# Hybrid mixer: the order of VectorE's work around the inverse root of the keys and the scaled r rows

### Which function is being tuned?

```python
r, k, v, wd, ad, gd = jnp.split(pc, [...], axis=-1)         # pc: projection, mixed with its shift by mu
w_log = -jax.nn.softplus(-(w0 + jnp.tanh(wd) @ w_up)) - 0.5
decay = jnp.exp(-jnp.exp(w_log))
a = jax.nn.sigmoid(a0 + ad @ a_up)
kk = heads(k * k_k)
kk = kk / jnp.maximum(jnp.sqrt(jnp.sum(kk * kk, axis=-1, keepdims=True)), 1e-12)   # the inverse root
k = k * (1.0 + (a - 1.0) * k_a)                                                   # KP
o = rwkv7_recurrence(rh, heads(decay), kh, vh, -kk, kk * ah)
o = layer_norm(o, ...)
o = o + jnp.sum(rh * kh * r_k, axis=-1, keepdims=True) * vh                       # the bonus
```

### What does the change do?

In VectorE's program for each layer, the copy of the squared keys' sums and the inverse root (with the weight split of `ahead(c0 + 4)`) stand ahead of the two steps that make KP. The product RH stands directly behind the shifted r, and the instructions that make RBI behind it; the wait for RBI's semaphore moves down to the evictions of KR. The tile CMR, which holds the shifted r, is laid over UU, no longer over RH, so that RBI can read it when RH has been written.

```diff
-        WT, CMR, RBI, ZT, SCV = SGW, RH, GB, GC, PCV[:, 0:2, 0:S]
+        WT, CMR, RBI, ZT, SCV = SGW, UU, GB, GC, PCV[:, 0:2, 0:S]
...
                 V_.tensor_tensor(flat_(PPV), flat_(CB), flat_(SGW_), ALU.subtract).then_inc(s["pc_ready"], 1)
+                ahead(c0 + 4)
+                dve.wait_ge(s["kk_mm"], 3 * l + 1)
+                link(V_.tensor_copy(NX, BANK[5][:, 0:8]))
+                rsqrt(KKR, NX, NT, eps=1e-24, floor=True, done="kk_in")
                 dve.wait_ge(s["up_ready"], 3 * l + 2)
                 for i in R(2):
                     last = V_.tensor_scalar(KP[:, i, :], AV[:, i, :], 1.0, col(f"rk_k_a{l}", i), ALU.subtract, ALU.mult)
                 link(last)
                 link(V_.scalar_tensor_tensor(flat_(KP), flat_(KP), 1.0, flat_(CMK), ALU.add, ALU.mult))
-                ahead(c0 + 4)
-                dve.wait_ge(s["kk_mm"], 3 * l + 1)
-                link(V_.tensor_copy(NX, BANK[5][:, 0:8]))
-                rsqrt(KKR, NX, NT, eps=1e-24, floor=True, done="kk_in")
                 ahead(c0 + 5)
...
                 link(shifted(CMR, PCV[:, 0:2, :], 0, 2))
+                dve.wait_ge(s["pexp_ready"], 3 * l + 3)
+                V_.tensor_tensor(flat_(RH), flat_(CMR), flat_(PP), ALU.mult).then_inc(s["row_in"], 1)
                 for i in R(2):
                     last = V_.scalar_tensor_tensor(RBI[:, i, :], CMR[:, i, :], col(f"rk_r_k{l}", i), KP[:, i, :],
                                                    ALU.mult, ALU.mult)
                 last.then_inc(s["kk_in"], 1)
-                dve.wait_ge(s["kk_in"], 2 * l + 2)
-                dve.wait_ge(s["pexp_ready"], 3 * l + 3)
-                V_.tensor_tensor(flat_(RH), flat_(CMR), flat_(PP), ALU.mult).then_inc(s["row_in"], 1)
                 ahead(c0 + 9)
                 pair(BR, UPPER64, 4)
+                dve.wait_ge(s["kk_in"], 2 * l + 2)
                 pair(KR, UPPER64, 6)
```

### What does the profiler show before the change?

How to read it: one execution, slowest core, us unless ns; L and a number is a source line. 1 busy time by engine, 2 the same in 40 slices (tenths; PEclk the granted TensorE clock), 3 DMA queues, 4 the chain that set the end, 5 groups by cost and what they waited for, 6 DMA issues and landing times.

```text
span 2707.3 us, 40704 instructions
## 1 busy us (share of the span) xinstructions
PE 2571.3 (95%) x15296; PEld 2261.5 (84%) x15296; DVE 1919.0 (71%) x2609; ACT 1465.5 (54%) x1870; POOL 63.1 (2%) x137
## 2 busy tenths in 40 slices
PE   8999999699999999999999899889899899898998
PEld 8689987588888888888888799888899899787997
DVE  5555565489899989998998755687655655787554
ACT  4553353377777777777777633522533533523433
POOL 7000000000000000000000000000000000000000
PEclk9899999799999999999999899988999999989999
DMA  6255543199999999999999865422555456313553
GB/s 194 85 157 186 179 133 120 62 347 364 348 354 366 355 353 351 369 351 354 360 363 365 257 187 186 140 71 79 171 185 184 154 186 186 109 55 102 173 184 101
DMA packets 481893, 597.23 MB, mean 221 GB/s; under 512 B 21882, under 2 KB 313154, under 8 KB 481760
## 3 DMA queue, kind: packets, MB, share of 16 engines
q1 hardware_dynamic: 478048, 589.47, 64.5%
q0 software_dynamic: 3712, 6.00, 0.8%
HBM read 594.35 MB, written 1.05 MB: 220 GB/s over the span
## 4 chain that ended last, share of the span: by engine, by line
PE 88%; DVE 8%; ACT 2%; issue 1%; DMA 0%; DVEq 0%; SPq 0%; ACTq 0%
PE bank L600 23%; PE bank L757 23%; PE bank L783 11%; PE bank L612 11%; PE bank L584 5%; PE bank L581 2%; PE bank L815 2%; PE bank L1312 1%; DVE arena L2596 1%; PE bank L873 1%; PE bank L768 1%; DVE wlo_ring L1914 1%; PE bank L1047 1%; PE bank L704 1%; PE bank L1128 1%
## 5 line engine op out<-in xcount | busy, mean ns | idle before, releaser
L1914 DVE TENSOR_TENSOR wlo_ring<-raw_ring,whi_ring 128x1024 fp32r<-128x1024 f32 (+1 forms) x1122 | 1319.7, 1221 | 136.7 <-ACT whi_ring L1360 128.5
L1360 ACT CAST whi_ring<-raw_ring 128x1024 fp32r<-128x1024 f32 (+1 forms) x1122 | 1140.6, 1053 | 206.1 <-DMA raw_ring<-in_od_exp_w_dram 152.4
L600 PE MATMUL bank<-xhi,whi_ring 128*128 128x256 f32 x1760 | 499.6, 284 | 0.4 <-DVE xlo L1971 0.4
L600 PE MATMUL bank<-xhi,wlo_ring 128*128 128x256 f32 x1760 | 499.1, 284 | 0.0
L600 PE MATMUL bank<-xlo,whi_ring 128*128 128x256 f32 x1760 | 499.0, 284 | 0.0
L600 PEld LDWEIGHTS bank<-xhi,whi_ring 128*128 128x128 f32 x1760 | 338.0, 192 | 4.7 <-issue 0.7
L600 PEld LDWEIGHTS bank<-xlo,whi_ring 128*128 128x128 f32 x1760 | 338.0, 192 | 3.9
L600 PEld LDWEIGHTS bank<-xhi,wlo_ring 128*128 128x128 f32 x1760 | 338.0, 192 | 0.0
L1989 DVE TENSOR_TENSOR hid<-sil,bank 128x256 f32<-128x256 f32 x110 | 46.4, 422 | 402.1 <-ACT sil L1411 402.1
L1411 ACT ACTIVATE sil<-bank 128x256 f32<-128x256 f32 x110 | 42.3, 385 | 500.0 <-PE bank L600 500.0
L757 PE MATMUL bank<-whi_ring,xg0hi 128*128 128x512 f32 x448 | 180.5, 403 | 1.1 <-issue 1.1
(11 more groups left out here) (502 smaller groups left out, 3858.3 us busy)
## 6 DMA issues: line engine op xcount, KB each, us to landing
raw_ring<-in_od_exp_w_dram SPq DMA_DIRECT2D x672, 512.0 KB, 5.4
raw_ring<-in_ffn_w_gate_dram SPq DMA_DIRECT2D x88, 512.0 KB, 3.9
raw_ring<-in_ffn_w_up_dram SPq DMA_DIRECT2D x88, 512.0 KB, 5.4
raw_ring<-in_ffn_w_down_dram SPq DMA_DIRECT2D x88, 512.0 KB, 5.3
raw_ring<-in_ev_ffn_w_dram SPq DMA_DIRECT2D x66, 512.0 KB, 5.2
raw_ring<-in_w_in_dram SPq DMA_DIRECT2D x42, 512.0 KB, 4.0
raw_ring<-in_od_w_in_dram SPq DMA_DIRECT2D x24, 512.0 KB, 3.9
raw_ring<-in_ev_w_in_dram SPq DMA_DIRECT2D x20, 512.0 KB, 5.2
```

The costliest lines, as they stand in the source:

```text
L600: last = mm(BANK[qb][:, half * S:half * S + n], w[:, kt, :], x, start=(kt == 0 and a == 0), stop=(kt == KT - 1 and a == 2))
L1360: nc.scalar.copy(WHI[:, slot, 0:n], RAW[:, slot, 0:n]).then_inc(s["hi_ready"], 1)
L1914: V_.tensor_tensor(WLO[:, slot, 0:n], RAW[:, slot, 0:n], WHI[:, slot, 0:n].bitcast(F32), ALU.subtract)\
```

### How long did it take before?

| what | value |
|---|---|
| median of 3 executions | 2709.63 us (2705.88 to 2712.53) |
| the profiled execution | 2709.04 us, span 2707.3 us |
| TensorE matmul busy | 2571.3 us, 95% of the span |
| VectorE busy | 1919.0 us, 71% |
| ScalarE busy | 1465.5 us, 54% |
| chain that ended last, by engine | TensorE 88%, VectorE 8%, ScalarE 2% |
| TensorE busy, 1756 to 1764 us / granted clock | 5.35 of 8.00 us / 1.00 |
| TensorE busy, 1764 to 1783 us / granted clock | 18.67 of 19.00 us / 0.91 |
| TensorE busy, 1783 to 1793 us / granted clock | 5.03 of 10.00 us / 0.75 |

### Did it help?

Run time stayed within half a per cent, down by 0.26%.

| | kernel before | after the change |
|---|---|---|
| median, executions side by side | 2707.88 us (2697.58 to 2715.0, 15) | 2699.06 us (2692.3 to 2702.89, 15) |
| the profiled execution's span | 2707.3 us | 2697.6 us |
| TensorE matmul busy | 2571.3 us | 2564.7 us |
| VectorE busy | 1919.0 us | 1920.4 us |

The ratio is 0.9974, 95% interval 0.9963 to 0.9984, which is 7.0 us (4.3 to 10.0) of 2707.88. The two medians lie 8.8 us apart; this document goes by the ratio, which has an interval. In the repeat of the whole change further down, one of its 12 executions took 5107.43 us and is left out of the ratio.

The account below looks back on a forecast made before the run. Where the change acts, TensorE's waits on VectorE were taken to set the end: 2.6 us (root ahead of KP) plus 0.6 (RH ahead of bonus rows) plus 0.4 (clock), so 2709.6 - 3.6 = 2706.0 us, range 2701.5 to 2710.5.

### Why the prediction fell short

Some names first. TensorE stands still twice in each of two layers: before it spreads the inverse root of the keys over the rows, which 48 projection matmuls (units 5 and 6) follow, and before it makes the products BR and KR from RH, the scaled r rows. KP are the mixed keys and the bonus rows are r and KP multiplied; VectorE made each of them just ahead of what TensorE waited for.

The prediction said: the 2.6 and 3.8 us in which TensorE stands still end on VectorE, so what stands just ahead of them is on the path. **Right.** Running KP twice made the kernel 6.0 us slower, and each half of the change alone shortened the stretch that it acts on: the root moved alone by 1.4 us, RH moved alone by 0.9 us a layer.

It said: taking KP from in front of the inverse root gives 1.3 us a layer and VectorE's slack hides KP behind it. **Right.** From VectorE's scan to its eviction of the last unit ahead of RH (unit 8) the kernel before took 25.37 us in an execution with full clock, and 24.0 us with the root first: 1.38 us in each layer, 2.8 us in all. The work behind KP was not late; TensorE went through without a gap.

It said: the bonus rows leave RH's path, but TensorE's 0.9 us head start ends at the weight split that stands ahead of BR's first eviction, so the gain is 0 in the first layer and 0.6 us in the second. **This term was mis-sized, and here the prediction failed: 0.6 us was counted, 1.9 us was measured.** It took the trace's VectorE wait of none and 0.63 us for a property of the two layers. It is a property of the execution: it depends on how early the granted clock falls to 1.2 GHz behind the 3.8 us pause. In the first trace, first layer, the clock fell 1.5 us after BR's first matmul, when the first eviction had begun. The kernel before, traced again, had 0.50 granted from the first matmul, and VectorE idle 1.03 us at that eviction in both layers.

Over the ten layers traced with RH behind the bonus rows, the stretch from unit 8's eviction to the first masking took 9.44 to 10.36 us, 10.04 us as a mean. Over the six traced with RH first it took 9.11 or 9.12 us every time. The part is worth 0.93 us a layer, 1.9 us in all, three times the forecast. Some 0.33 us of the 0.93 was there even where the clock fell too late to delay the first eviction (9.44 against 9.11 us in the first trace), where the prediction had 0; the other 0.60 us is put down to VectorE waiting for slowed products, 0.63 and 1.03 us in the rows where it shows.

The mechanism is that the products of BR now start 0.9 us earlier and run beneath VectorE's bonus rows and split. In the ten layers with the 3.8 us pause the clock fell at most 1.5 us behind the start of the first product, and before it in four; in the six with the 2.9 us pause it fell 0.9 to 2.2 us behind that start. In three of those six BR's 16 products were done at full clock, in 1.71 us; in the other three they took 2.02 to 2.38 us and still nobody waited. Whether products slow from their first matmul would be hidden in full no run shows.

It said: the shorter pause may spare low clock, counted at 0.4 us in all. **The mechanism is real; the size was too small.** In the traces here the clock fell during the spread or the units behind it in none of eight layers with a pause of 1.3 us, in two of six with 2.6 us, and in two of two with 4.0 us. The two of six were the two layers of one execution out of three, so they are less than six separate draws. Each fall cost 1.5 us. Two of six at 1.5 us is 0.5 us a layer, 1.0 us in all, as an estimate from few executions. A gain of that size fits the run in which TensorE's pause was filled with 11 matmuls of no use and VectorE left alone: it showed no difference (ratio 0.9998, 0.9988 to 1.0007).

The main cause of the outcome is therefore the order of VectorE's work: 1.38 us (root ahead of KP) and 0.93 us (RH ahead of the bonus rows) off the path in each of two layers, 4.6 us, and about 1.0 us of low clock that follows the long pause in some executions. That makes 5.6 us. Of the 4.6 us, 3.4 would be there at full clock (1.38 and 0.33 us a layer), close to the 3.2 us forecast for the order; the other 1.2 us is waiting for products that the low clock slowed. So what the prediction missed is in the main what the clock costs in these two places: 2.2 us by these traces, where it counted 0.4. The two comparisons of the whole change measured 7.0 us (4.3 to 10.0) and 7.3 us (3.8 to 11.1), which hold the 5.6; whether the 1.4 to 1.7 us between are chance or low clock elsewhere stays open. The mean granted clocks of the second comparison (0.9661 before, 0.9680 changed, about 1.5 us for each 0.001) put 2.9 us on the clock in all, as an estimate, which would leave 0.7 us for places outside the two stretches. The single parts agree too: root alone 4.1 us (1.4 to 6.8) for 3.8 us by these terms, RH alone a ratio of 0.9994 (0.9984 to 1.0004), 1.6 us, for 1.9.

The 9.7 us between the first two profiled spans must not be read as the gain. Their mixer stretches differ by 3.23 and 3.74 us. Some 2.8 us more lie later in the second layer, where the same TensorE instructions, from the last level's products to the small state products, took 33.9 us before and 31.1 us after. This is the clock of the one execution and not the change: from the same start to the sums that TensorE makes for the convolution branch (L1261), the kernel before took 41.7 and 41.6 us in the two layers of its first trace and 38.8 us in both of its second, and the changed kernel 41.8 and 38.8 us, then 40.3 us in both.

The forecast range was also set around a median of three executions, 2709.63 us. With 15 the kernel before stood at 2707.88 us, and it scatters from 2697.58 to 2715.0 us. With that centre the same forecast would have been 2704.3 us, and a range as wide as the recorded one would have ended at 2699.8 us, still above 2699.06.

### What carries over to other kernels?

Where one engine waits for another at a single point, look at what the second does in its last microsecond before that point, and put what nobody needs yet behind it; 1.3 us of such work was worth 1.4 us each time, and cost 2.9 us when it was doubled, half of it by the low clock. A head start that seems to end at the next wait can still pay, if the work that starts earlier is sometimes slow: it moves beneath work that is going on anyway. And a wait length read from one trace is one draw; where the clock can fall just there, compare the stretch over several traces before a zero goes into the sum.

### What did the runs show of the hardware?

The same instructions behind the same 2.6 us pause ran at 1.00 of the clock in one execution of the kernel before and at 0.77 (7.44 instead of 5.94 us for 48 matmuls) in another. The fall did not come in the pause: in the first trace, first layer, the granted clock was still 1.00 from 1763 to 1764 us, with the spread under way, and 0.51 from 1764 to 1766 us. In the second layer it fell 0.4 us into the spread. Rows show only two levels in such stretches, matmuls 0.12 us apart or 0.21 us apart, and means between them are mixtures.

The Trainium skill's page "TensorE: Matmul & The Clock Gate" says in its section "What's actually happening" that a gate passes the clock at one of two rates according to how busy TensorE has lately been, and that the number of slow matmuls differs from run to run of one kernel. The traces here agree on both counts: 0.50 and 1.00 as the two levels, and, for the same instructions, 5.94 and 7.44 us in the units and 9.44 to 10.36 us in RH's part.

The products of BR and KR, behind the 2.9 or 3.8 us pause, ran at the lower level at least in part in every trace here, the changed kernel's too (0.50 granted from 1785 to 1788 us). The change did not prevent that for KR, whose 16 products took 3.1 us in every layer traced with RH first. For BR it came later or not at all, and cost nothing.
